# Order of the first feed-forward units and layout of the x load in a hybrid streaming encoder step

### What is the reference?

```python
h = _rmsnorm(x, g_mix[0])
x = x + _pool_mixer(h, pool_prev[0], pool_mask, w_pool[0], pool_scale[0])
h = _rmsnorm(x, g_ffn[0])
x = x + (jax.nn.silu(h @ w1_dense[0]) * (h @ w3_dense[0])) @ w2_dense[0]      # 1024 -> 3584 -> 1024
...   # gate with the per-layer embedding, shared K/V, attention layer, top-2-of-8 experts, final norm
```

### What does the change do?

The host lays x out so that one partition's four chunks are one row of 5 KB, instead of four rows of 1,280 bytes, and the two x loads are issued behind the loads of feed-forward units 0 and 1 instead of in front of them. TensorE runs chunks 0 to 3 of the first unit, then chunks 0 to 3 of the second, then chunks 4 to 7 of both together; the first part waits for two added chunks instead of four, and for the split of the first unit alone. VectorE adds chunks 0 to 3 in a row, then takes their four low parts, then makes the split of the second unit (`lo(2)`), and goes on with chunks 4 to 7 as before.

```diff
--- before.py
+++ after.py
@@ -250,11 +250,12 @@
                 if t == 0:
                     sp.dma_start(gB, A["g_rows"]).then_inc(g_loaded, 16)
             trunk(Q_POOL)
+            trunk(Q_UP)
             sp.dma_start(vec[:, :, :], A["vec"]).then_inc(vec_loaded, 16)
-            xin = A["xT"].rearrange("(k p) t -> p k t", p=P)
+            trunk(Q_UP + 1)
             for c in (0, 4):
-                sp.dma_start(xT[:, c:c + 4, :], xin[:, c:c + 4, :]).then_inc(x_loaded[c // 4], 16)
-            for q in range(Q_UP, Q_UP + 5):
+                sp.dma_start(xT[:, c:c + 4, :], A["xT"][:, c * T:c * T + 4 * T].rearrange("p (k t) -> p k t", k=4)).then_inc(x_loaded[c // 4], 16)
+            for q in range(Q_UP + 2, Q_UP + 5):
                 trunk(q)
             sp.dma_start(br[:, :], A["br"]).then_inc(small_loaded, 16)
             sp.dma_start(sinks[:, :], A["sinks"]).then_inc(small_loaded, 16)
@@ -769,8 +770,6 @@
 
                 w = [tuple(unit(q + n, KC)) for n in range(len(banks))]
                 for k in range(KC):
-                    if s == 1 and k == KC - 1:
-                        norm(1)
                     pe.wait_ge(hl_ready, KC * s + k + 1)
                     for (wh, wl), bank in zip(w, banks):
                         for f in range(2):
@@ -780,8 +779,32 @@
                         last.then_inc(left, 1)
                 last.then_inc(unit_done, len(banks))
 
-            pe.wait_ge(x_ready, 4)
-            chunk_by_chunk(Q_UP, (0, 2), 1)
+            def first_units():
+                w = [tuple(unit(Q_UP, KC))]
+
+                def part(n, k):
+                    for f in range(2):
+                        last = mm3(PS[:, 2 * n + f, 0:T], w[n][0][:, k, P * f:P * f + P], w[n][1][:, k, P * f:P * f + P], Ah3[:, k, :], Al3[:, k, :],
+                                   k == 0, k == KC - 1, skip_group_check=True)
+                    return last
+
+                pe.wait_ge(x_ready, 2)
+                for k in range(4):
+                    pe.wait_ge(hl_ready, KC + k + 1)
+                    part(0, k)
+                w.append(tuple(unit(Q_UP + 1, KC)))
+                pe.wait_ge(x_ready, 4)
+                for k in range(4):
+                    part(1, k)
+                for k in range(4, KC):
+                    if k == KC - 1:
+                        norm(1)
+                    pe.wait_ge(hl_ready, KC + k + 1)
+                    part(0, k)
+                    last = part(1, k)
+                last.then_inc(unit_done, 2)
+
+            first_units()
             for j in range(2, 6):
                 up_unit(j)
             with pe.Fori(1, 4) as i:
@@ -1172,9 +1195,12 @@
                 v.wait_ge(hh_ready, c + 1)
                 low(Al3[:, c, :], PS[:, c, 0:T], Ah3[:, c, :], hl_ready)
             lo(1)
-            lo(2)
             v.wait_ge(vec_loaded, 16)
             for c in range(KC):
+                if c == 4:
+                    for d in range(4):
+                        low_g(1, G_FFN0, d)
+                    lo(2)
                 if c % 4 == 0:
                     v.wait_ge(x_loaded[c // 4], 16)
                 if c < KC - 1:
@@ -1183,7 +1209,7 @@
                     v.wait_ge(unit_done, Q_POOL + 1)
                 nc.vector.scalar_tensor_tensor(out=xT[:, c, :], in0=PS[:, c, 0:T], scalar=vec[:, POOL_SC, c:c + 1],
                                                in1=xT[:, c, :], op0=ALU.mult, op1=ALU.add).then_inc(x_ready, 1)
-                if c:
+                if c > 4:
                     low_g(1, G_FFN0, c - 1)
             low_g(1, G_FFN0, KC - 1)
             tree(1)
@@ -1574,7 +1600,7 @@
     ins = {
         "x_rows": np.concatenate([a["x_prompt"][0], a["x_sample"][0]], 0),
         "g_rows": np.broadcast_to(a["g_mix"][0], (P, D)),
-        "xT": np.concatenate([a["x_prompt"][0], a["x_sample"][0]], 0).T,
+        "xT": np.concatenate([a["x_prompt"][0], a["x_sample"][0]], 0).T.reshape(KC, P, T).transpose(1, 0, 2).reshape(P, KC * T),
         "pT": np.concatenate([a["p_prompt"][:, 0], a["p_sample"][:, 0]], 1).transpose(0, 2, 1),
         "hist": a["state_pool"][0, 0],
         "vec": np.stack(vecs, 1),
```

### Where does the old version spend its time?

How to read it: one execution, slowest core, us unless ns; L and a number is a source line. 1 busy time by engine, 2 the same in 40 slices (tenths; PEclk the granted TensorE clock), 3 DMA queues, 4 the chain that set the end, 5 groups by cost and what they waited for, 6 DMA issues and landing times.

```text
span 1502.2 us, 23058 instructions
## 1 busy us (share of the span) xinstructions
PE 1457.0 (97%) x7942; PEld 1277.2 (85%) x7942; DVE 1209.7 (81%) x1448; ACT 1007.1 (67%) x1271; POOL 34.9 (2%) x62
## 2 busy tenths in 40 slices
PE   5999999999998999999999999999999999999996
PEld 5999999999977888888888888888888888888776
DVE  6645455458876799999989999899989999999886
ACT  4433334346684777877877877777787787787673
POOL 2000000000000000000000000000000000000000
PEclk9999999999999999999999999999999999999998
DMA  9443343435502899999999999999999999999941
GB/s 350 143 168 140 140 169 141 145 144 189 173 39 95 300 377 386 364 389 387 363 395 385 353 404 375 375 390 374 371 399 369 390 377 377 391 364 405 363 159 36
DMA packets 66820, 437.59 MB, mean 291 GB/s; under 512 B 8484, under 2 KB 12196, under 8 KB 15697
## 3 DMA queue, kind: packets, MB, share of 16 engines
q1 hardware_dynamic: 63584, 426.77, 73.6%
q0 software_dynamic: 2768, 9.89, 2.5%
q10 hardware_dynamic: 416, 0.26, 0.1%
HBM read 428.11 MB, written 8.77 MB: 291 GB/s over the span
## 4 chain that ended last, share of the span: by engine, by line
PE 91%; DVE 5%; ACT 1%; issue 1%; DMA 1%; SPq 0%; POOL 0%; DVEq 0%; ACTq 0%
PE PS L692 89%; PE PS L1027 2%; DVE s_Sl L1102 1%; DMA s_raw<-in_w_trunk 1%; PE PS L992 0%; DVE s_rstd L1111 0%; DVE s_Al L1115 0%; ACT s_Sh L419 0%; DVE s_hT L1136 0%; DVE s_st L1331 0%; DVE s_G L1273 0%; DVE s_Al L1107 0%; DVE s_G L1346 0%; PE PS L1052 0%; DVE s_G L1268 0%
## 5 line engine op out<-in xcount | busy, mean ns | idle before, releaser
L1102 DVE TENSOR_TENSOR s_Sl<-s_raw,s_Sh 128x1024 fp32r<-128x1024 f32 x798 | 938.6, 1220 | 130.2 <-ACT s_Sh L419 127.4
L419 ACT ACTIVATE s_Sh<-s_raw 128x1024 fp32r<-128x1024 f32 x798 | 800.0, 1052 | 223.6 <-PE PS L692 222.8
L692 PE MATMUL PS<-s_Sh,s_Ah 128*128 128x512 f32 x1344 | 529.6, 394 | 1.2 <-DVE s_Al L1107 1.2
L692 PE MATMUL PS<-s_Sh,s_Al 128*128 128x512 f32 x1344 | 523.9, 390 | 0.0
L692 PE MATMUL PS<-s_Sl,s_Ah 128*128 128x512 f32 x1344 | 523.3, 389 | 0.0
L692 PE MATMUL PS<-s_Ah,s_Sh 128*128 128x320 f32 x1008 | 316.6, 314 | 9.6 <-DVE s_xT L1184 4.5
L692 PE MATMUL PS<-s_Al,s_Sh 128*128 128x320 f32 x1008 | 313.5, 311 | 0.0
L692 PE MATMUL PS<-s_Ah,s_Sl 128*128 128x320 f32 x1008 | 313.3, 311 | 0.0
L692 PEld LDWEIGHTS PS<-s_Sh,s_Al 128*128 128x128 f32 x1344 | 252.2, 188 | 53.1
L692 PEld LDWEIGHTS PS<-s_Sh,s_Ah 128*128 128x128 f32 x1344 | 252.4, 188 | 52.2 <-issue 1.4
L692 PEld LDWEIGHTS PS<-s_Sl,s_Ah 128*128 128x128 f32 x1344 | 252.6, 188 | 50.6
(11 more groups left out here) (189 smaller groups left out, 576.0 us busy)
## 6 DMA issues: line engine op xcount, KB each, us to landing
s_raw<-in_w_moe SPq DMA_DIRECT2D x336, 1024.0 KB, 6.1
s_raw<-in_w_trunk SPq DMA_DIRECT2D x63, 1024.0 KB, 4.8
y_dram<-s_G POOLq DMA_DIRECT2D x3, 512.0 KB, 4.0
s_xT<-in_xT SPq DMA_DIRECT2D x2, 640.0 KB, 12.2
out_yT<-s_hT SPq DMA_DIRECT2D x4, 320.0 KB, 2.4
s_G<-in_x_rows SPq DMA_DIRECT2D x2, 512.0 KB, 5.8
rows_dram<-s_G SPq DMA_DIRECT2D x2, 512.0 KB, 2.8
s_G<-y_dram SPq DMA_DIRECT2D x2, 512.0 KB, 7.4
```

Of the source, the lines that this page charges most:

```text
L419: nc.scalar.activation(Sh[:, q % NSPL, o:o + UNIT // 2], raw[:, q % NRAW, o:o + UNIT // 2], ACT.Copy).then_inc(hi_ready, 1)
L692: return nc.tensor.matmul(out, w, m, start=start, stop=stop, **kw)
L1102: last = nc.vector.tensor_tensor(Sl[:, q % NSPL, o:o + UNIT // 2], raw[:, q % NRAW, o:o + UNIT // 2], Sh[:, q % NSPL, o:o + UNIT // 2].bit ...
```

### How fast was the old version?

| | before |
|---|---|
| time, median of 3 (range) | 1501.95 us (1501.81 to 1503.29) |
| the profiled execution: own time, span | 1503.93 us, 1502.2 us |
| PE busy | 1457.0 us (97%) |
| PEld busy | 1277.2 us (85%) |
| DVE busy | 1209.7 us (81%) |
| ACT busy | 1007.1 us (67%) |
| chain that ended last, by engine | PE 91%, DVE 5%, ACT 1%, issue 1%, DMA 1% |
| one half of a weight split on DVE (L1102, 128x1024) | 1220 ns, 798 times |
| x load (`s_xT<-in_xT`), 2 issues of 640 KB | 12.2 us from issue to landing |

### Faster or slower?

The kernel needs nearly the same time, 0.19% less.

The changed kernel took 1500.05 us (median of 20 runs, 1497.84 to 1501.45) against 1502.4 us (20 runs, 1500.91 to 1505.02) for the kernel before: ratio 0.9981, 95% interval 0.9975 to 0.9987, which is 1.9 to 3.8 us less, 2.9 in the middle. That is 0.19%, just inside the 0.2% bound. The forecast was 1498.8 us, range 1497.6 to 1500.8: the measured median lies in the range, 1.25 us above the forecast.

What follows compares the result with a forecast made beforehand. TensorE, holding 91% of the chain that ended last, was taken as the bound. Its sum of squares moving from 45.54 to 42.3 us gained 3.2 us, from 1502 to 1498.8 us, range 1497.6 to 1500.8.

Steps and rivals of the forecast that it cites:

- one chain of positions: From TensorE's first-unit start to the sum of squares: start 3.5 us earlier, sum going on at 42.3, 3.2 us gained.
- TensorE's earlier start: At the first feed-forward unit: four added chunks and one low part put TensorE's start at 28.1 us, 3.5 us earlier.
- The sum waits for the tree: At the sum of squares: the tree ends at 42.2 instead of 43.54 us, and TensorE goes on at 42.3.
- The clock: First unit's matmuls: TensorE reaches the sum at 42.0 us if the clock falls again, otherwise 40.5, then waits 1.7.
- the slow case: First unit's matmuls: the clock falls again after the change, so TensorE comes to the sum of squares at 42.0 us.
- the forecast's indifference: At the sum of squares: whether the clock falls or not, TensorE goes on at 42.3 us, gaining 3.2 us.
- No clock loss from the new wait: Behind the sum of squares: a wait of 1.35 us elsewhere left the clock at 1.00; halving would return 1.5 us.
- The loads: In the start-up: x loads land later but are wanted only at 25.7 us, so no wait for them is expected.
- The rival of the forecast: Clock after the new wait and late pooling weights or x eat the gain: 1502 us, unchanged; within 0.2% had 0.42.

Runs made afterwards that it cites:

- the fillings with 17 and with 12 matmuls: Extra matmuls in TensorE's wait ahead of the first unit: 17 in the kernel before, ratio 0.9982; 12 in the kernel with new loads and TensorE's order, 0.9974.
- the third kernel with a filled wait: The kernel before with 34 extra matmuls in TensorE's wait of 4.50 us ahead of the first unit; ratio to the kernel before 1.0007.

### Why was the prediction right?

The forecast was 3.2 us less, out of one chain of positions. The main cause of the measured outcome is the order of work: VectorE makes the second feed-forward unit's split behind the first four chunks, TensorE runs the first unit's four chunks without it, and with that the sum of squares, in front of the last chunk of the first two units, came 3.45 us earlier (18.70 instead of 22.15 us after the start of the first unit's split), and nothing behind it gave this back (1456.63 against 1456.66 us from the sum to the end). With this order of work alone, x loaded as before, the stretch was 18.70 us too.

1. **TensorE's earlier start.** Forecast 28.1 us, measured 28.07. The first unit needs its own split, the first added chunks and one low part; with the second unit's split of 2.36 us moved behind four low parts, the wait of 4.50 us became 1.04. Both engines' orders are needed for it. With VectorE's order (and the new loads) alone TensorE started 8.57 us behind the start of the first unit's split and with TensorE's alone 6.94 us behind it, against 4.80 with both and 8.28 with neither.

2. **The sum waits for the tree** (VectorE's additions of the squares). Forecast: the tree ends at 42.2 and TensorE, there earlier, goes on at 42.3. Measured: 41.92 and 41.97, with a wait of 1.27 us on TensorE. Of the difference of 0.3 us, 0.12 is an earlier start-up. The rest is a term sized too small: the forecast took 0.69 and 0.63 us for the two waits of VectorE that fall away, but its operations of 0.55 us start only 0.46 us apart where none stands between them, so each wait taken out also gave some 0.09 us of overlap. The tree came 1.50 us earlier behind the split's start (18.65 instead of 20.15 us), not 1.32. That the tree is the gate was shown by moving four of ScalarE's squares into its wait of 3.97 us: the tree came earlier, TensorE did not wait, and the stretch fell by another 1.43 us (17.27 us; ratio to the kernel before 0.9963, 0.9950 to 0.9977). So about 1.4 us of TensorE's earlier arrival were lost to the tree, which is why a start 3.48 us earlier, with 1.4 us less for the 84 matmuls at full clock, gave 3.45 us and not 4.9.

3. **The clock.** The forecast counted 3.3 us at granted clock 0.50 (1.2 GHz) in the kernel before, and took it as making no difference after the change, since the tree is the later gate either way. In the changed kernel the clock stayed at 1.00 (2.4 GHz). With its start at 28.07 and the 13.87 us of the slow case TensorE would have come to the sum at 41.94, about when the tree ended, so for this kernel the forecast's indifference holds. What it is worth was measured in the old order: with TensorE's wait of 4.50 us filled by 3.96 us of extra matmuls the clock stayed at 1.00 and the sum came 1.49 us earlier (20.66 instead of 22.15 us). Elsewhere it can matter more. With TensorE's order alone the start was 1.34 us earlier, but in the profiled execution the clock was at 0.50 for the first 5.8 us of the unit, behind a wait of 3.18 us, and only 0.21 us was left; with that wait filled the stretch fell from 21.94 to 20.21 us. Its 11 runs were 1.7 us below before (0.3 to 3.0), so the loss is probably not that large in each execution; one alone was profiled. The wait of 1.04 us left the clock at 1.00 in both profiles that have it; that so short a wait is always safe is not shown, for in the start-up the clock fell behind waits of 1.41 to 1.69 us. The Trainium skill, page "TensorE: Matmul & The Clock Gate", section "HAM oscillation — how this bites in real kernels", tells that a wait between bursts of matmuls lets the clock drop, so that the next burst starts at the lower one, at a cost of half the throttled duration. The traces agree that the burst starts low, and put the cost a little below half: one matmul starts 0.267 us behind the other at 0.50 and 0.147 us at 1.00, so 45% of the slow time is lost. That is 1.5 us of 3.3 (the filled wait gave 1.49 back) and 2.6 us of 5.8 (15.00 instead of 12.42 us for the 84 matmuls).

4. **No clock loss from the new wait.** The forecast named 1.5 us as the price if the new wait at the sum halved the clock, and took the wait of 1.35 us at 366 us in the kernel before as evidence that it wouldn't:

```profile
367.62 0.39 PE L692 MATMUL PS<-s_Ah,s_Sh 128*128 128x320 f32 x1 [1.35 <-DVE s_Al L1115]
```

The windows behind the wait of 1.27 us in the changed kernel show 1.00. One such wait is thin evidence, since waits hardly longer did lower the clock in the start-up.

5. **The loads.** Forecast: x lands later but is not waited for. It was issued at 5.5 and 6.2 us instead of 3.9 and 4.4 and landed 15.3 us behind its issue instead of 12.2, so at about 22 us at the latest, and VectorE took it at 25.55 without a wait. With the new layout and order of the loads alone the ratio was 1.0000 (0.9991 to 1.0009), and with the order of work alone, x loaded as before, the stretch was 18.70 us as in the changed kernel. The Trainium skill, page "DMA: Bandwidth & Descriptors", section "Why small descriptors are slow (HBM only)", gives some 3 cycles of overhead a packet beside 32-byte beats; an estimate by it is 43 cycles for 1,280 bytes and 163 for 5,120, so about 5% of x's 1.31 MB, under 0.2 us at 400 GB/s. The trace agrees that a row is a packet (768 fewer, 3712 instead of 4480 in the load queue's first 40 us); no run here shows the 0.2 us, which lies inside the interval of 1.4 us to each side.

6. **The size.** The stretch gave 3.45 us and the medians 2.35 us, the ratio 2.9 (1.9 to 3.8). The interval holds both the forecast's 3.2 and the stretch's 3.45, and the order of work alone measured 3.9 us less (2.4 to 5.3), so it is not shown that the medians give less than the stretch. What the forecast left out is the scatter between executions: it took three runs of the kernel before (median 1501.95) as its level, where twenty gave 1502.4, with a range of 4.1 us. It gave a chance of 0.55 to a gain of more than 0.2% and 0.42 to one within 0.2%; with 0.19% the less likely of the two came true, by a hair. That the mechanism is right is shown by the positions; that the median fell into a range of 3.2 us is weak support for it.

The rival of the forecast, that late pooling weights or a clock drop would eat the gain, fell: the clock stayed at 1.00, and the split started at 20.6 to 23.3 us with the new loads and at 20.4 to 23.4 with the old.

### What carries over to other kernels?

When a start is moved forward, look for the next gate on the same engine and price the gain up to there: here the sum of squares, which took 1.4 us and gave it back when four squares were made in ScalarE's idle time. Reorder both sides of a hand-over together; one side alone gave 0.1% (TensorE's) or nothing clear of the scatter (VectorE's). A wait ahead of a burst of matmuls costs its own length and also the clock behind it, so a change that leaves a wait too short for the drop can be worth more than the wait: with the next gate moved too, 3.48 us of earlier start and 1.4 us of clock gave 4.88 us. A wait that is only shortened, from 4.50 to 3.18 us, left 0.21 of 1.34 us in the execution profiled. And when single executions differ by more than the change is worth, read the positions between two fixed points of the trace, and keep the medians beside them.

### What did the runs show of the hardware?

The same wait does not always cost the same. Behind 4.50 us of idle time the first unit ran its first 3.3 us at 0.50 in the kernel before and its first 4.7 us in the kernel with the new loads alone; the clock had dropped 4.4 us behind the last matmul in the one, 2.4 us in the other. Behind waits of 1.04, 0.50, 0.49 and 0.66 us ahead of the first unit it stayed at 1.00, in five kernels.

The clearest case lies far behind the change, some 443 us behind the sum, where TensorE waits 2.7 us in all ten profiles. In seven the clock is at 0.50 for 3.4 us around and behind the end of this wait, in two (the fillings with 17 and with 12 matmuls) for 6.8 us, and in one not there at all. From the end of the wait to the first matmul with the identity (`s_ident`) it takes 6.81 us in the kernel before (the upper two rows) and 7.84 us with 17 matmuls filled in (the lower two):

```profile
488.62 0.23 PE L692 MATMUL PS<-s_tg,s_Pm 128*128 128x5 bf16 x3 [2.72 <-DVE s_tg L1423]
495.43 1.10 PE L992 MATMUL PS<-s_ident,s_G 128*128 128x128 f32 x8 [0.53 <-ACT s_sq L512]
...
485.09 0.24 PE L693 MATMUL PS<-s_tg,s_Pm 128*128 128x5 bf16 x3 [2.72 <-DVE s_tg L1428]
492.93 1.10 PE L996 MATMUL PS<-s_ident,s_G 128*128 128x128 f32 x8 [0.53 <-ACT s_sq L513]
```

This 1.0 us is most of the 1.3 us by which these two profiles are longer behind the sum (1457.95 and 1457.96 us). Whether the filling has to do with it is open: the third kernel with a filled wait, with 34 matmuls, has 1456.48 us.

The start-up has such a case too. Ahead of the pooling product TensorE waits for weights and low parts, and in three of ten profiles the clock dropped behind that wait. The kernel before (wait of 1.68 us), whose TensorE windows are these (A:B, length, PE busy, clock, DMA share, GB/s):

```profile
17.00:18.00 1.00, 0.07 (x1) 0.94 1.09 451
18.00:19.00 1.00, 1.00 (x4) 0.50 0.94 389
19.00:20.00 1.00, 1.00 (x6) 0.50 1.03 430
```

took 5.46 us from the first pooling product to the first unit's split, the order of work alone (wait of 0.42 us, clock at 1.00) 3.94 us. The length of the wait alone does not tell them apart: it dropped behind 1.68, 1.69 and 1.41 us and held behind 1.55 and 1.83 us. This drop, 1.0 to 1.5 us, and the landing of the pooling weights, 11.8 to 13.5 us, make up most of the 3 us by which the profiles' start-ups differ, nearly as much as the change itself gives. Something else differs too: in the kernel with the loads and VectorE's order the last 28 matmuls on `s_G` ahead of the pooling product took 5.58 us, in the kernel before 3.34 us, and the granted clock reads 1.00 in both. The cause is open.
